# A float32 MLP with its up products by Strassen's seven block products, in two stages

**Trace summary.** One profiled execution on the slowest core, in us unless ns is written; L12 is line 12 of the kernel. 1 busy time (PEld: TensorE's weight loads), 2 busy tenths in 40 slices (PEclk: granted clock), 3 DMA queues, 4 the chain that ended last, 5 costly groups with the idle time before them and its releaser, 6 DMA issues.

```text
span 2962.5 us, 37607 instructions
## 1 busy us (share of the span) xinstructions
PE 2755.1 (93%) x14679; PEld 2426.8 (82%) x14679; DVE 1319.3 (45%) x2139; ACT 804.1 (27%) x1612; POOL 88.2 (3%) x197
## 2 busy tenths in 40 slices
PE   7997995999799689899699999999999999999997
PEld 7986664888589577687699999999998999999996
DVE  5873373332210544322444444444456454454454
ACT  4221223232321444322321212121223222222221
POOL 0003000000000000000000000000000000000000
PEclk9998997999899799899899999999999999999999
DMA  5346875334531643544611111111115111111101
GB/s 162 118 139 169 249 197 181 113 132 146 192 92 48 240 157 101 195 173 167 227 43 43 42 42 42 42 42 42 43 65 195 47 51 47 44 55 44 42 29 57
DMA packets 227978, 315.48 MB, mean 106 GB/s; under 512 B 72094, under 2 KB 166878, under 8 KB 227549
## 3 DMA queue, kind: packets, MB, share of 16 engines
q1 hardware_dynamic: 203116, 291.67, 29.8%
q0 software_dynamic: 4736, 13.11, 1.5%
q10 hardware_dynamic: 20016, 9.21, 1.1%
HBM read 219.93 MB, written 94.01 MB: 106 GB/s over the span
## 4 chain that ended last, share of the span: by engine, by line
PE 49%; DVE 1%; DMA 1%; POOL 0%; issue 0%; SPq 0%; ACT 0%; POOLq 0%; DVEq 0%; ACTq 0%
PE s_ps_up L83 8%; PE s_ps_up L81 8%; PE s_ps_up L82 8%; PE s_ps_dn L82 8%; PE s_ps_dn L83 8%; PE s_ps_dn L81 8%; DMA s_xs<-scr_h 1%; DVE s_xs L2494 1%; DMA s_up_raw<-in_w_up_dram 0%; DVE s_xs L2480 0%; POOL s_stat L2363 0%; SPq L2328 0%; DMA s_dn_raw<-scr_h 0%; DVE s_up_lo L2452 0%; DVE s_h_lo L2485 0%
## 5 line engine op out<-in xcount | busy, mean ns | idle before, releaser
L81 PE MATMUL s_ps_up<-s_h_hi,s_up_hi 128*128 128x384 f32 (+1 forms) x1536 | 502.0, 327 | 21.7 <-DVE s_h_lo L2530 21.7
L83 PE MATMUL s_ps_up<-s_h_hi,s_up_lo 128*128 128x384 f32 (+1 forms) x1536 | 502.0, 327 | 0.0
L82 PE MATMUL s_ps_up<-s_h_lo,s_up_hi 128*128 128x384 f32 (+1 forms) x1536 | 501.7, 327 | 0.0
L2480 DVE TENSOR_TENSOR s_xs<-s_xs,s_ps_dn 128x1024 f32<-128x1024 f32 x272 | 331.9, 1221 | 320.0 <-PE s_ps_dn L83 320.0
L81 PE MATMUL s_ps_dn<-s_dn_hi,s_a_hi 128*128 128x512 f32 x1088 | 424.2, 390 | 7.6 <-DVE s_xs L2480 7.6
L83 PE MATMUL s_ps_dn<-s_dn_hi,s_a_lo 128*128 128x512 f32 x1088 | 425.4, 391 | 0.0
L82 PE MATMUL s_ps_dn<-s_dn_lo,s_a_hi 128*128 128x512 f32 x1088 | 425.4, 391 | 0.0
L2390 ACT ACTIVATE s_r<-s_ps_up 128x384 f32<-128x384 f32 (+1 forms) x192 | 90.7, 474 | 1084.1 <-PE s_ps_up L83 1084.0
L81 PEld LDWEIGHTS s_ps_up<-s_h_hi,s_up_hi 128*128 128x128 f32 x1536 | 290.4, 189 | 25.8 <-issue 22.0
L2465 DVE SCALAR_TENSOR_TENSOR s_r<-s_ps_up,s_r 128x384 f32<-128x384 f32 (+1 forms) x192 | 102.3, 534 | 440.4 <-ACT s_r L2390 440.3
L82 PEld LDWEIGHTS s_ps_up<-s_h_lo,s_up_hi 128*128 128x128 f32 x1536 | 290.2, 189 | 3.7
(11 more groups left out here) (333 smaller groups left out, 3924.1 us busy)
## 6 DMA issues: line engine op xcount, KB each, us to landing
s_up_raw<-in_w_up_dram SPq DMA_DIRECT2D x32, 1024.0 KB, 5.5
s_dn_raw<-in_w_down_dram SPq DMA_DIRECT2D x32, 1024.0 KB, 5.0
scr_x<-s_x SPq DMA_DIRECT2D x34, 512.0 KB, 2.6
scr_h<-s_ht SPq DMA_DIRECT2D x34, 512.0 KB, 3.0
s_x<-in_x_prompt_dram SPq DMA_DIRECT2D x32, 512.0 KB, 4.4
s_t_in<-scr_h SPq DMA_DIRECT2D x17, 512.0 KB, 4.5
s_s<-scr_o SPq DMA_DIRECT2D x17, 512.0 KB, 4.4
s_x<-scr_x SPq DMA_DIRECT2D x17, 512.0 KB, 5.1
```

Source lines behind the costliest of these rows:

```text
L81: nc.tensor.matmul(out, w_hi, x_hi, start=first, stop=False)
L82: nc.tensor.matmul(out, w_hi, x_lo, start=False, stop=False)
L83: return nc.tensor.matmul(out, w_lo, x_hi, start=False, stop=last)
L2480: nc.vector.tensor_tensor(xs[:, t], xs[:, t], dn_ps[:, bank].rearrange("p a n -> p (a n)"), ALU.add).then_inc(sum_ok, 1)
```

**Starting point.**

| | before |
|---|---|
| time, median of 3 runs | 2966.12 us |
| profiled execution: its own time, its span | 2964.32 us, 2962.5 us |
| mean granted clock of TensorE | 0.967 of full speed |
| busy: TensorE, VectorE, ScalarE | 93%, 45%, 27% |
| chain of work that ended last: TensorE's share | 49% |
| of it up products, down products | 24%, 24% |
| DMA over the span | 315.48 MB, 106 GB/s |
| load of a source tile of the projection (512 KB), issue to landing | 4.4 us |
| TensorE's longest wait between 1100 us and the end | 21.7 us, ahead of the first up product |

**Task.**

```python
x = x + cross_attn(rmsnorm(x, g_xattn), mk, mv, w_q, w_o)   # ends in o @ w_o, w_o: 1024 x 1024
hm = rmsnorm(x, g_mlp)                                      # 2176 rows x 1024
x = x + jnp.square(jax.nn.relu(hm @ w_up)) @ w_down         # w_up: 1024 x 4096, w_down: 4096 x 1024
y = rmsnorm(x, g_final)
```

**Patch.**

`output_projection` becomes `attended_projection`: beside the norm (now with the gain `g_mlp`) it forms, for each tile, the seven 128 x 256 operands of Strassen's scheme (Winograd's form) from the four quarters of the transposed tile, splits them into halves, and stores both halves as `h2` (1.8 MB a tile in place of 0.5 MB). A tile's two halves of 64 rows and the two halves of the 1024 inputs are the blocks. `mlp` becomes two stages. `mlp_up` takes three groups of 6, 6 and 5 tiles and 8 chunks of 512 hidden columns; for each it forms the seven weight operands on VectorE, and issues seven products in place of eight, of which four add onto a bank that already holds an earlier product. The squared ReLU goes to DRAM scratch `a`. `mlp_down` reads it back and adds up the down products over two groups (8 and 9 tiles).

```diff
-def product3(nc, out, w_hi, w_lo, x_hi, x_lo, first, last):
+def product3(nc, out, w_hi, w_lo, x_hi, x_lo, first, last, onto=False):
...
+    nc.tensor.matmul(out, w_hi, x_hi, start=first, stop=False, skip_group_check=onto)
...
+def attended_projection(nc, outer, io, scr):
...
+                def store_operands(t):
+                    sp.wait_ge(hlo_ok, t + 1)
+                    sp.dma_start(scr["h2"][t], hs[:, t % 2].bitcast(F32)).then_inc(h_st[t % 2], 16)
...
+                for t in range(TILES):
+                    store_x(t)
+                    if t >= 2:
+                        store_operands(t - 2)
+                    if t + 2 < TILES:
+                        load_source(t + 2)
+                        load_x(t + 2)
...
+                for t in range(TILES):  # ScalarE
+                    if 1 <= t < LAST:
+                        source_half(t + 1)
+                    square(t)
+                    if t >= 1:
+                        take_normed(t - 1)
+                    if t >= 2:
+                        operand_halves(t - 2)
...
+                def operand_sums(t):
+                    o = [h[:, t % 2, n] for n in range(8)]
+                    dve.wait_ge(h_ok, 2 * t + 2)
+                    nc.vector.tensor_tensor(o[2], o[7], o[0], ALU.subtract).then_inc(hsum_ok, 1)
+                    nc.vector.tensor_tensor(o[4], o[5], o[7], ALU.subtract).then_inc(hsum_ok, 1)
+                    dve.wait_ge(hsum_ok, 4 * t + 1)
+                    nc.vector.tensor_tensor(o[1], o[5], o[2], ALU.subtract).then_inc(hsum_ok, 1)
+                    dve.wait_ge(hsum_ok, 4 * t + 3)
+                    nc.vector.tensor_tensor(o[6], o[3], o[1], ALU.subtract).then_inc(hsum_ok, 1)
+
+                def operand_halves(t):
+                    dve.wait_ge(hhi_ok, t + 1)
+                    nc.vector.tensor_tensor(hs[:, t % 2, 1], h[:, t % 2, 0:7], hs[:, t % 2, 0].bitcast(F32), ALU.subtract).then_inc(hlo_ok, 1)
...
+                for t in range(TILES):  # VectorE
+                    if 1 <= t < LAST:
+                        source_half(t + 1)
+                    residual_and_norm(t)
+                    if t >= 1:
+                        operand_sums(t - 1)
+                    if t >= 2:
+                        operand_halves(t - 2)
...
+def mlp_up(nc, outer, io, scr):
+    TILE_GROUPS = ((0, 6), (6, 6), (12, 5))
+    FC = 512
...
+                def load_operands(gi, i):
+                    t0, nt = TILE_GROUPS[gi]
+                    if gi:
+                        sp.wait_ge(mm, product(gi * CHUNKS - 1, i, 1))
+                    src = scr["h2"][t0:t0 + nt].rearrange("t p l i c -> p t l i c")
+                    for l in range(2):
+                        sp.dma_start(ops[:, 0:nt, l, i].bitcast(F32), src[:, :, l, i]).then_inc(ops_in[i], 16)
...
+                for q in range(LAST + 1):  # TensorE
+                    for i in range(7):
+                        if q % CHUNKS == 0:
+                            pe.wait_ge(ops_in[i], 32 * (q // CHUNKS + 1))
+                        for x in range(2):
+                            pe.wait_ge(wlo_ok, product(q, i, x))
+                            before(q, i, x)
+                            for k in range(4):
+                                rows, cols = slice(k * P, (k + 1) * P), slice(k * 64, (k + 1) * 64)
+                                nt = group(q)[1]
+                                ins = product3(nc, acc[:, x, PLACE[i], 0:wide(q)], w_hi[:, x, i, rows], w_lo[:, x, i, rows],
+                                               ops[:, 0:nt, 0, i, cols], ops[:, 0:nt, 1, i, cols], i < 3 and k == 0, k == 3, i >= 3)
+                            ins.then_inc(mm, 1)
...
+def mlp_down(nc, outer, io, scr):
+    FC = 512
+    UNITS = ((0, 1, 2, 3), (4, 5, 6, 7, 8))
...
-        output_projection(nc, outer, io, scr, "s8", "w_o", scr["o"], lambda t: scr["x1"][t], scr["x2"], scr["h2"])
-        mlp(nc, outer, io, scr)
+        attended_projection(nc, outer, io, scr)
+        mlp_up(nc, outer, io, scr)
+        outer.clear()
+        mlp_down(nc, outer, io, scr)
```

More of the change, by code:

```diff
@@ L2250, in mlp @@
-        tiles_of = [range(j * BM, (j + 1) * BM) for j in range(J)]
-        early_norms = (tiles_of[0], range(0, 2 * BM))
-        h_block = lambda j: range(j * BM, min((j + 1) * BM, groups[1][1]))
-        class Place:
-            def __init__(self, gi, c, odd, j):
-                self.t0, self.nt = groups[gi]
-                self.sizes = [min(BM, self.nt - BM * i) for i in range(J)]
-                self.gi, self.c, self.odd, self.j = gi, c, odd, j
-                self.chunk = gi * CHUNKS + c
-                self.block = self.chunk * J + j
-                self.side = (odd * J + j) % 2
-                self.before = sum(self.sizes[:j])
-                self.tile = gi * CHUNKS * GROUP + c * self.nt + self.before
-                self.size = self.sizes[j]
-                self.wide = self.size * P
-                self.early = gi == 0 and isinstance(c, int) and c * J + j < 2
-            def back(self, n):
-                gi, c, odd, j = self.gi, self.c, self.odd, self.j - n
-                while j < 0:
-                    c, odd, j = c - 1, 1 - odd, j + J
-                if isinstance(c, int) and c < 0:
-                    gi, c = gi - 1, c + CHUNKS
-                return Place(gi, c, odd, j)
-            def tiles_two_blocks_ago(self):
-                p = self.back(2)
-                return p.tile + p.size
@@ L2284, in over_chunks @@
[L2284 to L2292 removed]
+        ops = sb("ops", [P, 6, 2, 7, 256], F32R)
+        w_hi, w_lo = sb("w_hi", [P, 2, 7, 512], F32R), sb("w_lo", [P, 2, 7, 512], F32R)
+        raw = sb("raw", [P, 2, 2, 4, 256])
@@ new lines, in mlp_up, with group, wide, upper @@
+        relu_ok, a_ok, a_st = sem("relu"), sem("a"), [sem(f"a_st{x}") for x in range(2)]
+        def group(q):
+            return TILE_GROUPS[q // CHUNKS]
+        def wide(q):
+            return 64 * group(q)[1]
+        product = lambda q, i, x: 14 * q + 2 * i + x + 1
+        pair = lambda q, x: 2 * q + x + 1
+        def upper(x, e):
+            return raw[:, x, e, :, 0:P]
+        def lower(x, e):
+            return raw[:, x, e, :, P:2 * P]
+        def sums(x, n):
+            return s[:, x, n - 1].rearrange("p (k f) -> p k f", k=4)
@@ L2294, in mlp, with operand, half @@
+        def operand(x, i):
+            return (upper(x, 0), sums(x, 2), sums(x, 1), upper(x, 1), sums(x, 3), sums(x, 4), lower(x, 1))[i]
+        def half(t, x, i):
+            return t[:, x, i].rearrange("p (k f) -> p k f", k=4)
         with nc.Block() as block:
@@ new lines, in load_weights, with store_hidden @@
+                def load_weights(q, x, e):
+                    if q >= 1 and e == 0:
+                        sp.wait_ge(s34_ok, 2 * pair(q - 1, x))
+                        sp.wait_ge(wlo_ok, product(q - 1, 0, x))
+                    elif q >= 1:
+                        sp.wait_ge(wlo_ok, product(q - 1, 6, x))
+                    sp.dma_start(raw[:, x, e], up[2 * (q % CHUNKS) + x, e]).then_inc(raw_in[x][e], 16)
+                def store_hidden(q, x):
+                    sp.wait_ge(a_ok, 8 * q + 7 + x)
+                    col = 64 * group(q)[0]
+                    sp.dma_start(scr["a"][q % CHUNKS].rearrange("p f h n -> p (f h) n")[:, 4 * x:4 * x + 4, col:col + wide(q)],
+                                 c[:, x, :, 0:wide(q)]).then_inc(a_st[x], 16)
@@ new lines, in _ @@
+                load_weights(0, 0, 0)
+                load_operands(0, 0)
+                load_weights(0, 0, 1)
+                load_weights(0, 1, 0)
+                load_operands(0, 1)
+                load_weights(0, 1, 1)
+                for i in range(2, 7):
+                    load_operands(0, i)
+                for x in range(2):
+                    load_weights(1, x, 0)
+                for q in range(LAST + 1):
+                    turning = (q + 1) // CHUNKS if q < LAST and (q + 1) % CHUNKS == 0 else None
+                    for x in range(2):
+                        if q >= 1:
+                            store_hidden(q - 1, x)
+                        if q < LAST:
+                            load_weights(q + 1, x, 1)
+                        if turning is not None:
+                            load_operands(turning, x)
+                    if turning is not None:
+                        load_operands(turning, 2)
+                    if q + 2 <= LAST:
+                        for x in range(2):
+                            load_weights(q + 2, x, 0)
+                    if turning is not None:
+                        for i in range(3, 7):
+                            load_operands(turning, i)
@@ new lines, in _, with weight_half, step @@
+                for x in range(2):
+                    store_hidden(LAST, x)
+                for x in range(2):
+                    sp.wait_ge(a_st[x], 16 * (LAST + 1))
+            @block.scalar
+            def _(act):
+                def weight_half(q, i, x):
```

(349 more changed lines are left out.)

599 lines of the change are left out of this document (185 added, 414 removed).

**Outcome.** The kernel now needs 4.4% more time.

The kernel after takes 3096.05 us (median of 4 runs, 3094.73 to 3102.95) against 2966.28 us: a ratio of 1.044, 95% interval 1.0421 to 1.0459. It is 130 us slower. The profiled execution has a span of 3094.7 us and a mean granted clock of 0.948.

The account below looks back on a forecast made before the run. TensorE was taken to bound the time from the output projection on, with the projection becoming a load cycle: 2966 - 94 + 105 + 13 + 21 + 7 - 11 = 3007 us, 8 times in 10 between 2940 and 3065.

Parts of the forecast that it names:

- The up products shrink by an eighth: Up stage: products fall from 1.671 to 1.462 million columns at 0.449 ns a column, 94 us less.
- The new operands turn the projection into a cycle: Projection: the source load goes out 5.4 us later behind 1.8 MB; thirteen tiles at 8 us more, +105 us.
- The smaller terms: Outside the main two: projection's tail +13, drain and start +21, operand loads +7, shorter end and no switch -11 us.
- The projection's tail: End of the projection: a longer tail, +13 us.
- the start of the up stage: Up stage: operand loads at the start and at group switches, together +7 us.
- the gap between up and down: Between the two MLP stages: a new drain and start, +21 us.
- the shorter end: End of the kernel: a shorter end and no switch inside the MLP, together -11 us.
- The strongest way to the other side: Projection: load in time through shorter VectorE round or stores, matmuls still the bound; about 2902 us; faster given 0.17.

**Why the prediction came out slower, and why it was still too low.**

The kernel is 130 us slower for two reasons of about the same size, both in the order of instructions and not in the amount of work. In the projection the load of the next source tile stands behind the store of the operands in SyncE's queue: issued ahead of it, that alone gave back 84.8 us. In the up stage ScalarE makes the next weight half only after the squared ReLU of a finished block, which waits for VectorE's sum, and VectorE's next sum stands behind the low half that it makes of that weight: with the weight half made first, that alone gave back 85.8 us. With both, the kernel takes 2921.63 us against 2968.39 us before, and the up stage 693.8 us against an estimate of 750 us for eight products (from 0.449 ns a column in the long middle stretch of the MLP before), so the seven products do save time.

The forecast had the first reason and not the second. It said slower for the loss in the projection alone, and took the up stage for a gain; the step that failed is that gain. The kernel that it had priced is the one with ScalarE's order changed alone, which took 3010.25 us; that this lies so near to 3007 is partly luck, as the up stage still took 36 us more there than by the forecast's rate and the projection 20 us less (both worked out below). Step by step, against the forecast of 3007 us with a range of 2940 to 3065:

- *The up products shrink by an eighth: 94 us less.* This step failed. It carried the rate of a stretch in which TensorE never waited, 0.449 ns a column, over to a stage whose side engines had become part of its loop, and put their waits at nothing. By that rate the up stage takes 657 us; it took 784.0 us, 127 us more, and so was even longer than the about 750 us of the eight products. What was left out is the length of the round from one sum to the next (sum on VectorE, ReLU, square and high half on ScalarE, low half on VectorE), 2.82 us against 2.08 us of matmuls; the busy shares of VectorE (60%) and ScalarE (51%) do not show it. With ScalarE's order changed (the weight half ahead of the squared ReLU) the stage took 692.8 us, 91 us less: TensorE's waits for sums and partial sums fell by 67 us, from 85.5 to 18.3, and it was busy 24 us less for the same matmuls, at a mean granted clock of 0.98 in place of 0.97. Why it was busy longer with the first order was not tried apart.
- *The new operands turn the projection into a cycle of 19 to 20 us a tile, +105 us.* Right in mechanism, a little large in size: the period went from 11.7 to 18.2 us, and 13 tiles at 6.5 us are 85 us. The load was issued 4.5 us later, not 5.4, and landed 7.5 us after its issue, not some 8; how much each of the two is worth was not run apart. The longer wait for landing agrees with the Trainium skill, "DMA: Bandwidth & Descriptors", section "Queues, rings and completion order": each DMA engine takes the descriptors of a queue in order. Here the same 512 KB took 4.4 us behind a store of 0.5 MB and 7.5 us behind one of 1.8 MB, and 5.6 us with the load put ahead of that store; that the transfers share the bandwidth would fit as well, and no run tells the two apart.
- *No wait was priced for the banks.* A bubble that comes back in each chunk and ends when a PSUM bank is freed looks like too few banks. The Trainium skill says so, "Perfetto Trace Analysis", section "Optimization Strategy": consistent bubbles "can mean there isn't enough SBUF/PSUM for the next tile to be allocated". Here the order was enough: the banks were the same six in the run with ScalarE's order changed, and in 200 us in the middle of its up stage TensorE was busy all the time. Whether more banks would have hidden the round was not run.
- *The smaller terms.* The projection's tail and the start of the up stage cost 19 us together (13 and part of 7 were forecast), the gap between up and down 14.2 us (21), the shorter end gave 9.8 us (part of 11). They decide nothing. The cycle and the gap together came out some 27 us lower than forecast and hid that much of the 127 us; the forecast as a whole was 89 us too low.
- *What is left of the 94 us with both orders changed.* The up stage takes 693.8 us, 37 us over 657. TensorE waits 18.6 us there for sums and partial sums, all in the first 37 us and around the two group changes, where the granted clock is also lower: 0.87 in the first 37 us, 0.94 in the 60 us around each change, 0.99 to 1.00 between. How the rest of the 37 us splits was not tried apart. The windows below show it: span, TensorE's busy time (matmuls), loads, VectorE, ScalarE, GpSimd, granted clock, DMA.

```profile
1453.00:1490.00 37.00, 31.72 (x156) 30.85 (x157) 22.05 (x38) 13.27 (x27) 0.00 (x0) 0.87 0.76 238
1490.00:1690.00 200.00, 200.00 (x1150) 200.00 (x1149) 128.60 (x214) 108.94 (x214) 0.00 (x0) 0.99 0.44 143
1690.00:1750.00 60.00, 53.36 (x291) 52.48 (x291) 35.28 (x60) 29.71 (x60) 0.00 (x0) 0.94 0.74 243
...
1930.00:1990.00 60.00, 53.31 (x335) 52.84 (x334) 38.49 (x67) 31.64 (x68) 0.00 (x0) 0.94 0.68 224
```

- *The strongest way to the other side: the load still comes in time, the projection stays bound by matmuls, and the time is 2902 us.* The run with only the projection's order changed did bring that projection, and took 3011.25 us, because the up stage still had its rounds. The figure was near to what both orders together gave, 2921.63 us.

**What to carry to other kernels.**

A saving on the busiest engine counts only as far as the loops around it are shorter than its new time: add up the round from one use of a buffer to the next, through every engine that it passes in program order, and compare that with the matmuls it serves; busy shares of 50 to 60% say nothing of it. On an engine that runs in order, put work that waits for nothing new ahead of work that waits for another engine, and issue a load ahead of a store that has to wait. When a change moves work to another stage, cost it there first: about half of this loss lay in the projection, whose products did not change.

**What the runs showed of the hardware.**

Products that add onto a bank holding an earlier product, and moving operands read in runs of 64 elements, cost next to nothing: in the middle of the up stage with ScalarE's order changed, 1155 matmuls of 384 columns in 200 us are 0.451 ns a column, against 0.449 in the MLP before. In the projection, where TensorE waited 3.4 to 5.7 us ahead of each of 13 tiles, the granted clock fell from 1.00 to 0.87 on the mean (between the levels of 2.4 and 1.2 GHz); the period did not depend on it, as the load held it and VectorE never waited for TensorE there. With the source load issued ahead of the operands' store it was 1.00 again.
